# Two units of the next GEMM in a phase's tail, semaphores cleared one phase late, last stores awaited by their readers, and a 16-row chunk in column tiles

### What is the reference?

```python
for i in range(DEPTH):                                  # DEPTH = 2
    up, us = rmsnorm(hp, norm_mix[i]), rmsnorm(hs, norm_mix[i])
    if i % N_MIXERS == 0:                               # layer 0: top-k sparse attention
        mp, k1, v1, i1 = dsa_prompt(up, a_w_in[j], a_w_o[j])
        ms, k2, v2, i2 = dsa_sample(us, cache_k[j], cache_v[j], cache_kidx[j], a_w_in[j], a_w_o[j])
    else:                                               # layer 1: gated linear attention
        mp, s1 = gla_prompt(up, b_w_in[j], b_w_a2[j], b_b_a[j], b_norm[j], b_w_o[j])
        ms, s2 = gla_sample(us, state_gla[j], b_w_in[j], b_w_a2[j], b_b_a[j], b_norm[j], b_w_o[j])
    hp, hs = hp + mp, hs + ms
    hp = hp + sq_relu_mlp(rmsnorm(hp, norm_ffn[i]), ffn_w_up[i], ffn_w_down[i])
    hs = hs + sq_relu_mlp(rmsnorm(hs, norm_ffn[i]), ffn_w_up[i], ffn_w_down[i])
y_prompt, y_sample = rmsnorm(hp, norm_final), rmsnorm(hs, norm_final)
```

### What does the change do?

There are four parts. First, proj0a, out0, mlp0 and out1 compute the first two units of the next phase's first chunk in their own tail, into PSUM banks that both phases share, and the next phase starts at its third unit; one of the two stands ahead of the last two tiles' transposes, where there are any. Second, the semaphores of a phase are cleared when the program of the next has been opened, with no barrier behind the clearing. Third, the last stores of proj0b (from a stage slot that is attention's `oT`) and of attention (from a tile of its own) are waited for by the next phase, where the data is read or the tile is used. Fourth, the 16-column chunk of proj1a is no longer three units of 24 matmuls on split operands: its unsplit weights are multiplied with the high and the low part of the tokens as plain float32, the three token groups in the column groups 0, 32 and 64 of the array, 48 matmuls in all, with the three groups of a block issued one behind the other. The projection-and-score phase now runs six units (two of them already computed) before its interleaved plan, where it ran four.

The core of the diff:

```diff
 class Block:
 
 
+    ended = []
+
     def __init__(self, nc, name):
         self.nc, self.name, self.ctx, self.sems = nc, name, ExitStack(), []
+
+    def program(self):
+
+        if Block.ended:
+            self.nc.clear_and_free_semaphores(Block.ended)
+        Block.ended = self.sems
+        return self.nc.Block()
 
     def __enter__(self):
         self.ctx.__enter__()
         return self
 
     def __exit__(self, *a):
-        if a[0] is None:
-
-            self.nc.clear_and_free_semaphores(self.sems)
-            self.nc.all_engine_barrier()
         return self.ctx.__exit__(*a)
 
...
+        if t == NT - 1 and self.last_stored is not None:
+            e.wait_ge(*self.last_stored)
         e.dma_start(self.x[:, t % self.XS, :], self.src_dram(self.order[t])).then_inc(self.tile_in[t % self.XS], 16)
 
     def act_sumsq(self, e, t):
...
 
     NB = 4
 
-    def __init__(self, b, sh, chunks, preset, slot0=0, h=None, residual=None, next_w=None, acc_ring=4, loaded=False, orders=None):
+    def __init__(self, b, sh, chunks, preset, slot0=0, h=None, residual=None, next_w=None, acc_ring=4, loaded=False, orders=None, banks=None, pre=0, last_slot=None):
         self.b, self.sh, self.chunks, self.preset, self.h, self.residual = b, sh, chunks, preset, h, residual
         self.next_w, self.slot0 = next_w, slot0
         NB, self.NA = self.NB, acc_ring
-        self.acc = b.ps("acc", [P, self.NA, 512])
+        self.pre = pre
+        if banks is None:
+            self.acc = b.ps("acc", [P, self.NA, 512])
+        else:
+            self.acc = TwoSlots(*(z if z is not None else b.ps(f"acc{i}", [P, 512]) for i, z in enumerate(banks)))
         if any(c["out"] for c in chunks):
-            self.stage = b.sb("stage", [P, NB, GW])
+            own = b.sb("stage", [P, NB - (last_slot is not None), GW])
+            slots = [own[:, i, :] for i in range(own.shape[1])]
+            if last_slot:
+                slots.insert(last_slot[2], last_slot[0][:, 0:GW])
+            self.stage = TwoSlots(*slots)
         self.w_in = [b.sem("w_in0"), b.sem("w_in1")]
         self.whi_done, self.wlo_done = b.sem("whi_done"), b.sem("wlo_done")
         self.first, self.loaded = not preset, loaded
         if self.first:
             self.w0_in = [b.sem("w0_in0"), b.sem("w0_in1")]
...
-        self.unit_done, self.unit_out = b.sem("unit_done"), b.sem("unit_out")
+        self.unit_done, self.unit_out, self.next_done = b.sem("unit_done"), b.sem("unit_out"), b.sem("next_done")
         if any(c["op"] == "silu" for c in chunks):
             self.sig, self.sig_done = b.sb("sigmoid", [P, NB, CW]), b.sem("sig_done")
-        self.stored = [b.sem(f"stored{i}") for i in range(NB)]
+        self.late = last_slot[2] if last_slot else None
+        self.stored = [last_slot[1] if i == self.late else b.sem(f"stored{i}") for i in range(NB)]
         self.res_in = [b.sem(f"res_in{i}") for i in range(NB)]
         if residual is not None:
             self.res = b.sb("residual", [P, NB, CW])
...
                 u["i"], u["op"], u["form"] = len(units), c["op"], c["form"]
+                u["narrow"] = c["form"] == "T" and M <= 32
+                u["p0"] = 32 * u["g"] if u["narrow"] else 0
                 u["stores"] = c["out"](u) if c["out"] else []
                 units.append(u)
...
         if ci >= 2:
-            act.wait_ge(self.unit_done, self.of[ci - 2][-1]["i"] + 1)
+            act.wait_ge(self.unit_done, self.of[ci - 2][-1]["i"] + 1 - self.pre)
         act.activation(self.sh.whi[:, self.slot(ci), :, 0:M], self.sh.raw[:, self.slot(ci), :, 0:M], ACT.Copy).then_inc(self.whi_done, 1)
 
...
         for s in range(self.NB):
-            if self.n_stores[s]:
+            if self.n_stores[s] and s != self.late:
                 sp.wait_ge(self.stored[s], self.n_stores[s])
 
...
 
+    def pe_narrow(self, pe, us):
+
+        i0, NA = us[0]["i"], self.NA
+        pe.wait_ge(self.wlo_done, self.splits(us[0]["c"]))
+        if us[-1]["i"] >= NA:
+            pe.wait_ge(self.unit_out, us[-1]["i"] - NA + 1)
+        assert us[0]["c"] == len(self.chunks) - 1
+        s, last, n = self.slot(us[0]["c"]), KB * 2 - 1, 0
+        for k in range(KB):
+            for x in (self.sh.xhi, self.sh.xlo):
+                for u in us:
+                    mm = pe.matmul(self.acc[u["p0"]:u["p0"] + u["m"], u["i"] % NA, 0:GW], self.sh.raw[:, s, k, 0:u["m"]],
+                                   x[:, k, u["g"] * GW:(u["g"] + 1) * GW].bitcast(F32), start=(n == 0), stop=(n == last))
+                    if n == last:
+                        mm.then_inc(self.unit_done, 1)
+                n += 1
+
+    def pe_next_unit(self, pe, form, x):
+
+        i = len(self.units) + x
+        if x == 0:
+            pe.wait_ge(self.wlo_done, self.splits(len(self.chunks)))
+        pe.wait_ge(self.unit_out, i - self.NA + 1)
+        s, last, n = self.slot(len(self.chunks)), KB * len(TERMS) - 1, 0
+        w, xT = (self.sh.whi, self.sh.wlo), (self.sh.xhi, self.sh.xlo)
+        for k in range(KB):
+            for a, c in TERMS:
+                if form == "T":
+                    lhs, rhs = w[a][:, s, k, x * P:(x + 1) * P], xT[c][:, k, 0:GW]
+                else:
+                    lhs, rhs = xT[c][:, k, x * P:(x + 1) * P], w[a][:, s, k, :]
+                mm = pe.matmul(self.acc[:, i % self.NA, 0:GW if form == "T" else CW], lhs, rhs, start=(n == 0), stop=(n == last))
+                n += 1
+        mm.then_inc(self.next_done, 1)
+
     def wait_unit(self, e, u):
         i, NB = u["i"], self.NB
-        e.wait_ge(self.unit_done, i + 1)
+        if i >= self.pre:
+            e.wait_ge(self.unit_done, i + 1 - self.pre)
         if i >= NB:
             e.wait_ge(self.unit_out, i - NB + 1)
         if u["stored_before"]:
 
     def act_sigmoid(self, act, u):
         i, s = u["i"], u["i"] % self.NB
-        act.wait_ge(self.unit_done, i + 1)
+        act.wait_ge(self.unit_done, i + 1 - self.pre)
         if i >= self.NB:
             act.wait_ge(self.unit_out, i - self.NB + 1)
         act.activation(self.sig[:, s, 0:u["n"]], self.acc[:, i % self.NA, 0:u["n"]], ACT.Sigmoid).then_inc(self.sig_done, 1)
...
         i, m, n, s = u["i"], u["m"], u["n"], u["i"] % self.NB
-        src = self.acc[0:m, i % self.NA, 0:n]
+        rows = slice(u["p0"], u["p0"] + m)
+        src = self.acc[rows, i % self.NA, 0:n]
         if u["op"] == "resid":
             cols = self.h[:, u["t"], u["c"] * CW:u["c"] * CW + n]
...
                         st.wait_ready(pe, t + 1)
                         gm.pe_unit(pe, head_units[t])
                 for u in body_units:
-                    gm.pe_unit(pe, u)
+                    if not u["narrow"]:
+                        gm.pe_unit(pe, u)
+                    elif u is gm.of[u["c"]][0]:
+                        gm.pe_narrow(pe, gm.of[u["c"]])
                 for u in tail_units:
                     gm.pe_unit(pe, u)
                     if u["t"] >= 2:
                         tail.pe_transpose(pe, u["t"] - 2)
                 if tail:
+                    tail.wait_ready(pe, GRP)
+                    gm.pe_next_unit(pe, follow, 0)
                     tail.pe_transpose(pe, NT - 2)
                     tail.pe_transpose(pe, NT - 1)
+                    gm.pe_next_unit(pe, follow, 1)
+                elif follow:
+                    gm.pe_next_unit(pe, follow, 0)
+                    gm.pe_next_unit(pe, follow, 1)
 
             @block.vector
             def _(dve):
...
-
-
-def mlp_phase(nc, name, sh, h, w_up, w_down, next_gamma, next_w=None, y=None):
+                if follow:
+                    dve.wait_ge(gm.next_done, 2)
+
+
+def mlp_phase(nc, name, sh, h, w_up, w_down, next_gamma, next_w=None, y=None, banks=None, pre=0):
 
 
...
                         g, j = u // FB, u % FB
-                        act.wait_ge(up_done, i * UU + (u + 1))
+                        if not (first and u < pre):
+                            act.wait_ge(up_done, i * UU + (u + 1 - pre))
                         if not (first and u < 2):
                             act.wait_ge(hid_lo_done, i * UU + (u - 1))
                         act.activation(relu[:, u % 2, :], up_acc[:, u % 3, 0:GW], ACT.Relu).then_inc(relu_done, 1)
...
                         g, j = u // FB, u % FB
+                        if first and u < pre:
+                            continue
                         if not (first and u < 3):
                             pe.wait_ge(relu_done, i * UU + (u - 2))
...
                         if last and y is None and half == 1 and t >= 2:
                             tail.pe_transpose(pe, t - 2)
 
+                def next_unit(j):
+
+                    tail.wait_ready(pe, GRP)
+                    n = 0
+                    for k in range(KB):
+                        for a, c in TERMS:
+                            mm = pe.matmul(up_acc[:, j, 0:GW], w_up_s[a][:, k, j * P:(j + 1) * P], x_s[c][:, k, 0:GW],
 ```

(97 more changed lines are left out.)

8 lines of the change are left out of this document (4 added, 4 removed).

### What did one profiled run look like?

How to read it: one execution, slowest core, us unless ns; L and a number is a source line. 1 busy time by engine, 2 the same in 40 slices (tenths; PEclk the granted TensorE clock), 3 DMA queues, 4 the chain that set the end, 5 groups by cost and what they waited for, 6 DMA issues and landing times. The chain is left out here.

```text
span 3049.1 us, 44796 instructions
## 1 busy us (share of the span) xinstructions
PE 2922.5 (96%) x17423; PEld 2662.2 (87%) x17423; DVE 1513.4 (50%) x2569; ACT 996.3 (33%) x1797; POOL 699.0 (23%) x406
## 2 busy tenths in 40 slices
PE   8899899989999999999989999988999999999998
PEld 8889877679899999999879899976989998989897
DVE  4489799842544444444451255546154444443445
ACT  3376578761221212112130244333031121212122
POOL 2221111112112111111121355544221111111211
PEclk9999999999999999999999999998999999999999
DMA  4422612342111111010104333266220101010111
GB/s 143 108 67 71 158 43 42 63 149 73 63 41 42 42 41 55 28 55 28 55 3 146 101 96 117 75 215 217 75 70 28 55 28 55 28 55 28 55 41 62
DMA packets 196023, 222.38 MB, mean 73 GB/s; under 512 B 27745, under 2 KB 172065, under 8 KB 195890
## 3 DMA queue, kind: packets, MB, share of 16 engines
q1 hardware_dynamic: 155490, 156.61, 16.7%
q10 hardware_dynamic: 40400, 63.97, 6.4%
HBM read 170.58 MB, written 49.95 MB: 72 GB/s over the span
## 5 line engine op out<-in xcount | busy, mean ns | idle before, releaser
L791 DVE TENSOR_TENSOR h<-mlp_dn_acc,h 128x512 f32<-128x512 f32 x576 | 397.4, 691 | 339.6 <-PE mlp_dn_acc L761 339.6
L780 DVE TENSOR_TENSOR mlp_sq<-mlp_relu 128x384 f32<-128x384 f32 x192 | 165.8, 863 | 555.1 <-ACT mlp_relu L684 555.1
L684 ACT ACTIVATE mlp_relu<-mlp_up_acc 128x384 f32<-128x384 f32 x192 | 94.5, 492 | 563.5 <-PE mlp_up_acc L746 563.5
L746 PE MATMUL mlp_up_acc<-end_xT_hi,end_w_hi 128*128 128x384 f32 x768 | 258.0, 336 | 2.3 <-PEq L70 2.3
L746 PE MATMUL mlp_up_acc<-mid_xT_hi,mid_w_hi 128*128 128x384 f32 x768 | 257.7, 336 | 2.5 <-PEq L70 2.5
L746 PE MATMUL mlp_up_acc<-end_xT_hi,end_w_lo 128*128 128x384 f32 x768 | 257.9, 336 | 0.0
L746 PE MATMUL mlp_up_acc<-end_xT_lo,end_w_hi 128*128 128x384 f32 x768 | 257.8, 336 | 0.0
L746 PE MATMUL mlp_up_acc<-mid_xT_hi,mid_w_lo 128*128 128x384 f32 x768 | 257.5, 335 | 0.0
L746 PE MATMUL mlp_up_acc<-mid_xT_lo,mid_w_hi 128*128 128x384 f32 x768 | 257.4, 335 | 0.0
L761 PE MATMUL mlp_dn_acc<-mid_w_hi,mlp_hid_hi 128*128 128x512 f32 x576 | 224.6, 390 | 0.0
L761 PE MATMUL mlp_dn_acc<-mid_w_lo,mlp_hid_hi 128*128 128x512 f32 x576 | 224.5, 390 | 0.0
(11 more groups left out here) (322 smaller groups left out, 7184.5 us busy)
## 6 DMA issues: line engine op xcount, KB each, us to landing
spare_w<-in_ffn_w_up ACTq DMA_DIRECT2D x15, 1024.0 KB, 5.4
mid_w_raw<-in_ffn_w_down ACTq DMA_DIRECT2D x15, 1024.0 KB, 4.8
end_w_raw<-in_ffn_w_up ACTq DMA_DIRECT2D x15, 1024.0 KB, 5.3
end_w_raw<-in_ffn_w_down ACTq DMA_DIRECT2D x15, 1024.0 KB, 4.8
proj_w_raw<-in_a_w_in SPq DMA_DIRECT2D x8, 1024.0 KB, 6.0
mid_w_raw<-in_b_w_in SPq DMA_DIRECT2D x6, 1024.0 KB, 6.3
spare_w<-in_b_w_in SPq DMA_DIRECT2D x5, 1024.0 KB, 7.6
qT<-proj0b_stage SPq DMA_DIRECT2D x24, 192.0 KB, 1.8
```

The costliest lines, as they stand in the source:

```text
L684: act.activation(relu[:, u % 2, :], up_acc[:, u % 3, 0:GW], ACT.Relu).then_inc(relu_done, 1)
L746: mm = pe.matmul(up_acc[:, u % 3, 0:GW], w_up_s[a][:, k, j * P:(j + 1) * P], x_s[c][:, k, g * GW:(g + 1) * GW], start=(n == 0), stop=(n == ...
L780: dve.tensor_tensor(sq[:, u % 2, :], relu[:, u % 2, :], relu[:, u % 2, :], ALU.mult)\
L791: dve.tensor_tensor(cols, dn_acc[:, v % 3, :], cols, ALU.add).then_inc(added, 1)
```

### What were the times without the change?

| | |
|---|---|
| time, median of 3 (lowest to highest) | 3053.84 us (3050.44 to 3054.59) |
| the profiled execution: time, span | 3050.92 us, 3049.1 us |
| mean granted TensorE clock | 0.983 of full speed |
| TensorE (PE) busy | 2922.5 us, 96% |
| TensorE weight loads (PEld) busy | 2662.2 us, 87% |
| VectorE (DVE) busy | 1513.4 us, 50% |
| ScalarE (ACT) busy | 996.3 us, 33% |
| GpSimd (POOL) busy | 699.0 us, 23% |
| moved by DMA | 222.38 MB, mean 73 GB/s |

### Did it help?

The edit hardly moved the run time (-0.37%).

The changed kernel takes 3040.77 us (median of 7, 3039.88 to 3042.66), the kernel before 3053.76 us in the same session (median of 7, 3050.16 to 3054.59). The ratio is 0.9963, with a 95% interval of 0.9953 to 0.9973: faster by 13.0 us, where 31 us had been forecast, and above the forecast range (3010 to 3038). The two profiled executions differ by less, because the one of before was among its quickest: spans of 3049.1 and 3039.0 us, 10.1 us apart. What follows is read from these two.

A forecast was written before the change was run, and what follows sets the result against it. TensorE, busy 96% of the span, was taken to bound the kernel. Tails 22, stores 4, clearing 2 and narrow chunk 5 made 33 us; less 2 for search rounds, 3053.8 - 31 = 3023 us, range 3010 to 3038.

The forecast's parts named there:

- the 6 us given to the tail of each output projection: At the end of both output projections: they end as the first MLP does, so two units computed there save 6 us each.
- The tail of the first MLP: At the first MLP's end: two units fill the gap and avoid most slow-clock loss, about 7 us saved.
- the two units between proj0a and proj0b: From proj0a to proj0b: two units (5.8 us) cover the 3.5 us wait for stores and barrier, 3 us saved.
- 2 us had been taken off: In attention: 2 us subtracted from the total saving for search rounds pushed into it.
- The stores awaited later: Ahead of attention and of the first output projection: the last store is no longer awaited, 2 us each, 4 us together.
- the semaphores cleared without a second barrier: At the nine phase boundaries: clearing late takes one barrier out of each, 2 us together.
- the narrow chunk: In proj1a's 16-column chunk: 48 plain fp32 matmuls in three column groups replace 72 matmuls of 12.5 us, 5 us saved net.
- The barrier term: At each of nine phase boundaries: one barrier less through late clearing, perhaps 0.3 us each, 2 us together.
- the time of one set of three: In the narrow chunk: a set over 384 columns takes some 0.38 us, scaled from attention's fp32 matmuls; sixteen sets 6 us.
- the 1 us taken off behind them: Behind the narrow chunk: 1 us of its 6 us saving is lost as the three evacuations come together.

### Why was the prediction partly right and its size wrong?

The direction was right, and the time fell by 13.0 us where 31 was forecast. The main cause of the missing part is a new wait at the start of both MLPs, 8.6 us in sum. The step that failed first is the 6 us given to the tail of each output projection, on the ground that it ends as the first MLP does. The tails do; the phases that follow do not. An MLP starts with ScalarE waiting 5.9 us for the down weights, splitting them in 1.9 us, and only then taking the first relu. With two of three PSUM banks already full, TensorE fills the third in 4.1 us and then waits for that relu, 3.83 us in the first MLP and 4.77 us in the second, and comes back at half clock (matmuls 0.320 us apart in place of 0.173). With the two relus taken ahead of that split, and nothing else moved, the kernel took 3030.1 us in place of 3040.8, and the stretches with the two MLPs' starts were 6.8 and 5.7 us shorter than without any tail units (901.6 against 908.4, 827.8 against 833.5): the 6 us each that had been forecast. In the changed kernel itself the two stretches were 1.3 us shorter and 1.3 longer than without tail units. The room for 12 us was there; what was not looked at was who frees the banks.

The tail of the first MLP was forecast to bring 7 us. From its last tiles to the start of the second phase behind it (proj1b) the kernel takes 144.2 us with the tail units and 152.3 without: 8.1 us. This step was right, and so was its reason, the filled gap and the clock that stays up.

For the two units between proj0a and proj0b 3 us was forecast as a gain; it was a loss of 4.5 us. The forecast took the 3.5 us wait at that boundary as the price of it. But the next phase holds a chain that does not shorten when TensorE has less to do: 32 search steps on ScalarE and VectorE, 144 us from first to last, which start only when the phase's loads, scores and relus are through; while they run VectorE is busy 129.0 of 136.7 us. Two units in front of the barrier make the phase start 4.1 us later, the first search step 6.2 and attention 4.5 us later (332.6 against 328.1 without tail units). The 2 us between the first two come from a second thing that was not looked at: the phase now runs six units ahead of its interleaved plan where it ran four, with four stage slots, and ScalarE stands 7.35 us for a store before it splits the queries. Two rounds of the top-k choice also moved into attention (85 in place of 83), for which 2 us had been taken off. Attention took 323.3 to 326.3 us in five kernels with 85 rounds, and 324.4 and 323.4 in the two with 83, so a cost of up to 2 us is neither shown nor excluded.

The stores awaited later and the semaphores cleared without a second barrier were put at 4 and 2 us, the narrow chunk at 5. Without tail units the three together brought 9.0 us, where 11 was forecast. The narrow chunk put back alone made the kernel 1.2 us slower, within its noise, and the stretch that holds it 0.9 us longer, so it is worth about 1 us and the other two about 8. The barrier term was too small: TensorE's wait fell by 0.6 to 0.7 us at six boundaries where no store was moved, in place of 0.3. The step that failed for the narrow chunk is the time of one set of three: 0.38 us was scaled from attention's rows by taking each of their eight matmuls as one that the program issues. The trace has two for each plain float32 matmul, so a set takes two times 0.32 us, 0.645 in all, and sixteen sets 10.5 us in place of 6. That the three column groups run side by side was right, and so was the 1 us taken off behind them (1.1 us more of waiting). The two moved stores went about as forecast, 2 us each: the wait ahead of attention fell by 1.9 us without the tail units, the one ahead of the first output projection by 2.8, which counts the barrier's share of about 0.6 at each.

In sum, of the 18 us that were missing, 10.7 were shown by the moved relus, about 7.5 lie at attention's start (4.5 lost where 3 was forecast as won) and about 4 in the narrow chunk; against them stand some 4 us more than forecast from the other parts. What stays open is how much of the loss at attention's start can be had back, by four units ahead of the plan or by less work for VectorE. Taking two of the search steps earlier halved the wait ahead of attention (8.3 to 4.75 us) and left its start where it was (332.6 against 332.8 us). With one top-k round less in the phase as well, attention started at 330.3, but the round that moved made attention 9.4 us longer.

### What carries over to other kernels?

Work moved in front of a phase boundary brings its time only if TensorE is what the next phase waits for from its first instant on: look at what the other engines do in the first microseconds of that phase, and at who frees the buffers that are now full when it starts. If a chain of loads and other engines runs the length of the phase, the work in front of the boundary delays it and can make the kernel slower there. An engine takes its work in the order of its program: one copy that waits for a buffer or a load (7.35 and 5.9 us here) holds back all that stands behind it. And before a rate is scaled from a row of a trace, check how many instructions of it one issued operation makes.

### What did the runs show of the hardware?

A plain float32 matmul with a 16-column weight stands in the trace as two matmuls. Three of them in three column groups start within 14 ns of each other, and a set over 384 columns takes 0.32 us, or 0.645 us for both. A split operand's matmul over the same columns took 0.173 us alone, so three groups on plain float32 took 10.5 us where three units of three terms took 12.5.

VectorE's `TENSOR_SCALAR` over 128x384 took 3.81 us beside a GpSimd `TENSOR_TENSOR` of 4.52 us, and 0.36 us without it. One top-k round more in front moved three such operations into GpSimd's splits and made attention 9.4 us longer.

A stand of TensorE of 3.8 us at the start of the MLP was followed by matmuls of 0.69 and 0.52 us in place of 0.34, while waits of 0.53 to 0.56 us at the same boundaries were followed by 0.41 us and then 0.34. Behind the stand the matmuls started 0.320 us apart, and else 0.173. The Trainium skill, "TensorE: Matmul & The Clock Gate", Part 1 (The HAM clock gate), has the distance of the starts of back-to-back matmuls at the columns divided by 1.2 GHz in the cold state and by 2.4 GHz, plus about 2.5 ns, in the warm: 0.320 and 0.163 us for 384 columns. The trace agrees on the first and has 0.173 for the second.
